# x and y stored tile by tile, a whole first tile per load, a third phase-table buffer, and copies spread over the program

### Which function is being tuned?

```python
x = x + 0.5 * SwiGLU_1(rmsnorm(x))               # D_MODEL 1024, D_FF 2816
q, k, v, u = split(rmsnorm(x) @ w_in)
A = sliding_window_attention(q, k, v)            # window 128, relative bias, sinks
B = s5_block(u, x0, ...)                         # 32 groups of 64 complex states, scan over tokens
x = x + concat(A, B) @ w_out
x = x + 0.5 * SwiGLU_2(rmsnorm(x))
y = rmsnorm(x)
# also returned: the last 128 keys and values, the last states, and for the samples
k_buf = concat(cache_k, k_new)[:, 4:]            # the caches moved on by four rows
v_buf = concat(cache_v, v_new)[:, 4:]
```

### Which lines change?

In DRAM and in SBUF, x and y change from [128, 8, 2112] to tile by tile, so that the 8 chunks of a tile lie behind one another on each partition. The first tile is loaded whole, in four pieces of two chunks (512 columns each, a row of 4 KB per partition), where before its first 256 columns came first, in rows of 1 KB, and then the others. The first norm and the first gate-up step are then over 512 columns. The first two weight loads wait for the second and the fourth of these pieces. Tiles 2, 3 and 4 are loaded at every fifth step rather than at every second. The DRAM-to-DRAM copies of the two caches (992 KB each) move from the setup to the last stage. The sine tables get a third output buffer, so a table waits for the store of the third one before it, not of the second.

```diff
-        self.din("xT", [128, KC, NT])
+        self.din("xT", [128, KC * NT])
...
         for p in range(4):
-            o, k0 = 256 * (p // 2), 4 * (p % 2)
-            tk = P.dma('sp', self.xT[:, k0:k0 + 4, o:o + 256], d["xT"][:, k0:k0 + 4, o:o + 256], self.slot("d_x0%d" % p),
-                       waits=tx[0:1] if p == 2 else [])
-            tx.append(tk)
+            tx.append(self.load_x(0, 2 * p, 2))
         self.feed = Feed(self.fring, self.weight_order())
-        self.feed.issue(waits=[tx[0]])
-        self.feed.issue(waits=[tx[2]])
+        self.feed.issue(waits=[tx[1]])
+        self.feed.issue(waits=[tx[3]])
         for p in range(2):
...
+            self.load_x(1, 4 * p, 4, [tx[3]])
         self.feed.issue(waits=[self.tok_x[(0, 1)]])
...
-        self.norm_now(0, 0, 6, 0, 256)
+        self.norm_now(0, 0, 6)
...
-        for st, h, us in self.ffn(0, 0, pre={1: self.second_quarter, 3: lambda: self.norm_now(0, 1, 7)}):
+        for st, h, us in self.ffn(0, 0, pre={2: lambda: self.norm_now(0, 1, 7)}):
             self.slot_no += 1
-            if self.slot_no % 2 == 0 and xrest:
-                self.load_rest(*xrest.pop(0))
+            if self.slot_no % 5 == 0 and xrest:
+                self.load_x(*xrest.pop(0), [self.h_read])
...
+        s0 = self.slot_no
         for st, h, us in self.ffn(1, 1, last=True):
...
+            if self.slot_no == s0 + 40:
+                s_cp = self.slot("d_cp")
+                P.dma('sp', d["ks"][:, 0:124, :], d["cK_nat"][:, 4:128, :], s_cp)
+                self.out_toks.append(P.dma('sp', d["vs"][:, 0:124, :], d["cV_nat"][:, 4:128, :], s_cp))
...
+    def xpart(self, ap, ti, k0, nk, o=0, n=None):
+
+        t0, nt = TT[ti]
+        n = nt if n is None else n
+        return ap[:, KC * t0 + k0 * nt:KC * t0 + (k0 + nk) * nt].rearrange("p (k n) -> p k n", k=nk)[:, :, o:o + n]
+
+    def load_x(self, ti, k0, nk, waits=()):
+        tk = self.P.dma('sp', self.xpart(self.xT[:, :], ti, k0, nk), self.xpart(self.dram["xT"], ti, k0, nk),
+                        self.slot("d_x%d%d" % (ti, k0)), waits=waits)
         for kc in range(k0, k0 + nk):
             self.tok_x[(kc, ti)] = tk
...
-                order = [(0, 0, 0, 256), (0, 0, 256, 256), (1, 0, 0, 512), (2, 0, 0, 512), (0, 1, 0, 512), (1, 1, 0, 512),
-                         (2, 1, 0, 512)] + order[6:]
+                order = [(0, 0), (1, 0), (2, 0), (0, 1), (1, 1), (2, 1)] + order[6:]
...
-        s_cp = self.slot("d_cp")
-        P.dma('sp', d["ks"][:, 0:124, :], d["cK_nat"][:, 4:128, :], s_cp)
-        self.out_toks.append(P.dma('sp', d["vs"][:, 0:124, :], d["cV_nat"][:, 4:128, :], s_cp))
...
-        out = [S[:, 1536 + 1024 * i:2560 + 1024 * i].rearrange("p (b a n) -> p b a n", b=2, a=2) for i in range(2)]
+        out = [S[:, 1280 + 1024 * i:2304 + 1024 * i].rearrange("p (b a n) -> p b a n", b=2, a=2) for i in range(3)]
...
         for it in range(8):
-            o, p = out[it % 2], ph[it % 2]
+            o, p = out[it % 3], ph[it % 2]
...
-            t_s = self.act(o[:, :, 1, :], p, AF.Sin, waits=[t, o_free[it % 2]], scale=self.sgc[:, 0:1])
+            t_s = self.act(o[:, :, 1, :], p, AF.Sin, waits=[t, o_free[it % 3]], scale=self.sgc[:, 0:1])
...
-            o_free[it % 2] = P.dma('sp', self.tabd[it], o, sl[it % 2], waits=[t_c, t_s])
+            o_free[it % 3] = P.dma('sp', self.tabd[it], o, sl[it % 3], waits=[t_c, t_s])
...
-        self.t_tabs = o_free[1]
+        self.t_tabs = list(o_free)
```

More of the change, by code:

```diff
@@ L230, in io @@
             self.din("wd%d" % f, [2, KC, 128, NJH, 128])
-        self.dout("yT", [128, KC, NT])
+        self.dout("yT", [128, KC * NT])
         self.din("win", [128, KC, 1280])
@@ L264, in alloc @@
         sb, nc, P = self.sb, self.nc, self.P
-        self.xT = sb("xT_s", [128, KC, NT], F32)
+        self.xT = sb("xT_s", [128, KC * NT], F32)
         self.hA = sb("hA_s", [128, KC * 1024], BF16)
@@ L349, in xs @@
     def xs(self, kc, ti):
-        t0, n = TT[ti]
-        return self.xT[:, kc, t0:t0 + n]
+        return self.xpart(self.xT[:, :], ti, kc, 1)[:, 0, :]
     def build(self):
@@ L364, in build @@
         for p in range(4):
-            o, k0 = 256 * (p // 2), 4 * (p % 2)
-            tk = P.dma('sp', self.xT[:, k0:k0 + 4, o:o + 256], d["xT"][:, k0:k0 + 4, o:o + 256], self.slot("d_x0%d" % p),
-                       waits=tx[0:1] if p == 2 else [])
-            tx.append(tk)
-        self.x_first = tx
+            tx.append(self.load_x(0, 2 * p, 2))
         self.feed = Feed(self.fring, self.weight_order())
-        self.feed.issue(waits=[tx[0]])
-        self.feed.issue(waits=[tx[2]])
+        self.feed.issue(waits=[tx[1]])
+        self.feed.issue(waits=[tx[3]])
         for p in range(2):
[L374 to L377, removed]
+            self.load_x(1, 4 * p, 4, [tx[3]])
         self.feed.issue(waits=[self.tok_x[(0, 1)]])
-        for kc in range(KC):
-            self.tok_x[(kc, 0)] = tx[kc // 4]
         sgen = self.setup_gen()
         next(sgen)
-        self.norm_now(0, 0, 6, 0, 256)
+        self.norm_now(0, 0, 6)
         xrest = [(ti, k0, 4) for ti in (2, 3) for k0 in (0, 4)] + [(4, 0, 8)]
@@ L501, in weight_order @@
         return items
[L503 to L507, removed]
+    def xpart(self, ap, ti, k0, nk, o=0, n=None):
[5 more added lines that the diff above has]
+                        self.slot("d_x%d%d" % (ti, k0)), waits=waits)
         for kc in range(k0, k0 + nk):
             self.tok_x[(kc, ti)] = tk
[L511 to L514, removed]
+        return tk
     def norm_now(self, gi, ti, bank, o=0, n=None):
@@ L573, in final_tile @@
         n = TT[ti][1] if n is None else n
-        t0 = TT[ti][0] + o
         sl = self.slot("d_out%d%d" % (ti, o))
@@ L580, in final_tile @@
                 if kc % 2 == 0:
-                    tk = self.P.dma('sp', self.dram["yT"][:, kc - 2:kc, t0:t0 + n], self.xT[:, kc - 2:kc, t0:t0 + n], sl,
+                    tk = self.P.dma('sp', self.xpart(self.dram["yT"], ti, kc - 2, 2, o, n), self.xpart(self.xT[:, :], ti, kc - 2, 2, o, n), sl,
                                     waits=[self.tok_x[(kc - 1, ti)]])
@@ L590, in ffn @@
             tok_a = {}
-            order = [(jj, ti, 0, TT[ti][1]) for jj in range(NJH) for ti in tiles]
+            order = [(jj, ti) for jj in range(NJH) for ti in tiles]
             if pre is not None and h == 0:
-                order = [(0, 0, 0, 256), (0, 0, 256, 256), (1, 0, 0, 512), (2, 0, 0, 512), (0, 1, 0, 512), (1, 1, 0, 512),
-                         (2, 1, 0, 512)] + order[6:]
-            left = {jj: sum(1 for e in order if e[0] == jj) for jj in range(NJH)}
+                order = [(0, 0), (1, 0), (2, 0), (0, 1), (1, 1), (2, 1)] + order[6:]
+            left = {jj: len(tiles) for jj in range(NJH)}
             wts = {}
-            for idx, (jj, ti, o, n) in enumerate(order):
+            for idx, (jj, ti) in enumerate(order):
                 if jj not in wts:
@@ L603, in ffn @@
                 wv4 = wv.rearrange("p (g k n) -> p g k n", g=2, k=KC)
+                n = TT[ti][1]
                 s = cnt % 2
@@ L607, in ffn @@
                 for kc in range(KC):
-                    t_g = self.mm(gps[:, :n], wv4[:, 0, kc, :], self.hs(kc, ti)[:, o:o + n], kc == 0, kc == KC - 1,
+                    t_g = self.mm(gps[:, :n], wv4[:, 0, kc, :], self.hs(kc, ti), kc == 0, kc == KC - 1,
                                   waits=([t_w] + self.psr[s] if kc == 0 else []) + [self.tok_h[(kc, ti)]], signal=(kc == KC - 1))
                 for kc in range(KC):
-                    t_u = self.mm(ups[:, :n], wv4[:, 1, kc, :], self.hs(kc, ti)[:, o:o + n], kc == 0, kc == KC - 1,
+                    t_u = self.mm(ups[:, :n], wv4[:, 1, kc, :], self.hs(kc, ti), kc == 0, kc == KC - 1,
                                   waits=(self.psr[2 + s] if kc == 0 else []), signal=(kc == KC - 1))
@@ L615, in ffn @@
                 self.psr[s] = [t_s]
-                t_a = self.tt(self.as_(jj, ti)[:, o:o + n], ups[:, :n], sg[:, :n], ALU.mult, waits=[t_s, t_u])
+                t_a = self.tt(self.as_(jj, ti), ups[:, :n], sg[:, :n], ALU.mult, waits=[t_s, t_u])
                 self.sg_rd[s] = [t_a]
@@ L920, in load_tab @@
             tab_tok[pr] = P.dma('sp', tab[b], self.tabd[pr // 2][:, pr % 2, :, :], tab_sl[b],
-                                waits=tab_rd[b] + [self.t_tabs])
+                                waits=tab_rd[b] + self.t_tabs)
         load_tab(0)
@@ L1553, in tabs_gen @@
         P = self.P
-        S = self.hB[:, 0:8192].bitcast(F32)
+        S = self.hB[:, :].bitcast(F32)
         jota = S[:, 0:256].bitcast(I32)
         ph = [S[:, 256 + 512 * i:768 + 512 * i].bitcast(I32).rearrange("p (b n) -> p b n", b=2) for i in range(2)]
-        j16, p16 = S[:, 1280:1296].bitcast(I32), S[:, 1296:1312].bitcast(I32)
-        out = [S[:, 1536 + 1024 * i:2560 + 1024 * i].rearrange("p (b a n) -> p b a n", b=2, a=2) for i in range(2)]
```

(14 more changed lines are left out.)

### What did one profiled run look like?

How to read it: one execution, slowest core, us unless ns; L and a number is a source line. 1 busy time by engine, 2 the same in 40 slices (tenths; PEclk the granted TensorE clock), 3 DMA queues, 4 the chain that set the end, 5 groups by cost and what they waited for, 6 DMA issues and landing times.

```text
span 1344.7 us, 21758 instructions; the slowest of 8 cores (1337.0 to 1344.7 us)
## 1 busy us (share of the span) xinstructions
PE 1246.0 (93%) x7798; PEld 588.6 (44%) x7798; DVE 676.5 (50%) x1439; ACT 394.9 (29%) x699; POOL 126.5 (9%) x210
## 2 busy tenths in 40 slices
PE   3866999998999999999989899999999899989997
PEld 1322444443545345444435443344444344444445
DVE  2535666555168538843353266568834453222235
ACT  3334321163222442223352113442233341101123
POOL 2111101011000000000110000000011000000000
PEclk9987999999999999999989999999999999999999
DMA  8594554348343334433483253344454267343413
GB/s 190 124 184 154 107 99 87 60 76 94 48 95 85 60 62 81 87 65 66 66 97 51 56 90 63 60 78 88 77 94 81 43 136 158 55 74 69 74 31 126
DMA packets 69960, 117.35 MB, mean 87 GB/s; under 512 B 26136, under 2 KB 36024, under 8 KB 69824
## 3 DMA queue, kind: packets, MB, share of 16 engines
q0 software_dynamic: 43632, 80.79, 38.4%
q1 hardware_dynamic: 26224, 35.18, 8.4%
HBM read 183.39 MB, written 15.37 MB: 148 GB/s over the span
## 4 chain that ended last, share of the span: by engine, by line
PE 77%; DVE 9%; issue 5%; ACT 4%; DMA 3%; SPq 1%; DVEq 0%; ACTq 0%; POOLq 0%
PE ps L204 70%; PE psy L204 6%; ACT L208 1%; DVE xT_s L214 1%; DMA wf<-wgu 1%; DVE hB_s L214 1%; ACT rt_s L208 1%; SPq L82 1%; DVE hA_s L211 1%; DMA scr_tab<-hB_s 1%; DVE mix_s L211 1%; DVE hA_s L214 1%; DVE mix_s L214 1%; DVE hB_s L211 1%; DVE aT_s L211 1%
## 5 line engine op out<-in xcount | busy, mean ns | idle before, releaser
L204 PE MATMUL ps<-hA_s,wf 128*128 128x512 bf16 (+1 forms) x1424 | 325.8, 388 | 40.9 <-ACT sg_s L208 21.6
L204 PE MATMUL ps<-hB_s,wf 128*128 128x512 bf16 (+1 forms) x2112 | 335.1, 319 | 7.8 <-ACT sg_s L208 3.3
L204 PE MATMUL ps<-aT_s,wf 128*128 128x512 bf16 (+2 forms) x1628 | 306.1, 343 | 11.5 <-DVE xT_s L214 9.3
L208 ACT ACTIVATE sg_s<-ps 128x512 f32<-128x512 f32 (+3 forms) x285 | 148.9, 535 | 556.5 <-PE ps L204 485.0
L211 DVE TENSOR_TENSOR aT_s<-ps,sg_s 128x512 bf16<-128x512 f32 (+2 forms) x221 | 130.2, 592 | 320.0 <-PE ps L204 226.4
L204 PEld LDWEIGHTS ps<-hB_s,wf 128*128 128x128 bf16 x2112 | 158.9, 98 | 180.5 <-issue 20.0
L204 PEld LDWEIGHTS ps<-hA_s,wf 128*128 128x128 bf16 x1424 | 140.9, 100 | 218.9 <-issue 65.6
L214 DVE SCALAR_TENSOR_TENSOR xT_s<-ps,xT_s 128x512 f32<-128x512 f32 (+2 forms) x208 | 117.9, 578 | 213.9 <-PE ps L204 213.5
L204 PEld LDWEIGHTS ps<-aT_s,wf 128*128 128x128 bf16 x1628 | 136.8, 98 | 170.6 <-issue 34.1
L82 POOL DMA_DIRECT2D wf<-wgu x88 | 47.0, 534 | 681.4 <-PE ps L204 619.1
L208 ACT ACTIVATE hB_s<-xT_s 128x512 bf16<-128x512 f32 (+2 forms) x104 | 47.1, 475 | 79.2 <-DVE xT_s L214 77.8
(11 more groups left out here) (171 smaller groups left out, 791.3 us busy)
## 6 DMA issues: line engine op xcount, KB each, us to landing
wf<-wgu POOLq DMA_DIRECT2D x88, 512.0 KB, 5.9
wf<-wd POOLq DMA_DIRECT2D x59, 352.0 KB, 4.5
xT_s<-xT SPq DMA_DIRECT2D x6, 1024.0 KB, 11.7
yT<-xT_s SPq DMA_DIRECT2D x12, 512.0 KB, 5.7
scr_tab<-hB_s SPq DMA_DIRECT2D x8, 512.0 KB, 3.9
hA_s<-scr_tab SPq DMA_DIRECT2D x16, 256.0 KB, 4.2
hB_s<-scr_tab SPq DMA_DIRECT2D x16, 256.0 KB, 3.9
wm_s<-wout POOLq DMA_DIRECT2D x12, 256.0 KB, 4.0
```

What stands on the lines that cost most here:

```text
L204: return self.P.op('pe', lambda e: e.matmul(out, lhsT, rhs, start=start, stop=stop, skip_group_check=skip), waits=waits, signal=signal)
L208: return self.P.op('act', lambda e: e.activation(out=out, in_=in_, func=func, **kw), waits=waits)
```

### How long did it take before?

| | |
|---|---|
| median of 3 runs | 1348.97 us |
| profiled execution: its own time | 1346.22 us |
| its span (core 0, the slowest; all cores 1337.0 to 1344.7) | 1344.7 us |
| TensorE busy, share of the span | 1246.0 us, 93% |
| VectorE, ScalarE, GpSimd busy | 50%, 29%, 9% |
| TensorE in the chain that ended last | 77% of the span |
| core 0, 0 to 50 us: TensorE busy, granted clock, rate of the DMA engines | 25.03 us, 0.99, 171 GB/s |
| core 0, 84 to 112 us: the same | 6.38 us, 0.67, 179 GB/s |
| other cores, 84 to 112 us: TensorE busy | 6.20 to 10.33 us |
| core 0, 120 to 140 us: TensorE | busy all 20.00 us with 94 matmuls, clock 1.00 |
| transfers that land, median: a 1 MB piece of x, a 512 KB sine table | 11.7 us, 3.9 us |

### What happened to the run time?

The edit hardly moved the run time (-0.45%).

The changed kernel takes 1342.12 us (median of 4 runs, 1341.68 to 1343.37), against 1348.03 us for the kernel before in 4 runs beside it. The ratio is 0.9955, with a 95% interval of 0.994 to 0.997. So it is faster by 5.9 us, where 22 were forecast.

The account below looks back on a forecast made before the run. It took TensorE's own stream, left alone by the change, as most of the span, and counted its standstills: 1349 − 17 (hole) − 5 (start) = 1327 us, with 0 to 1 us lost to the late copies; range 1315 to 1341.

Parts of the forecast that it names:

- the copies in the last stage: Last stage: the moved cache copies meet weight loads with two chunks of slack, 0 to 1 us lost.
- the hole near 100 us: TensorE's 21.62 us wait at 90 to 112 us: 0 to 8 us stays, about 17 us comes back, some as clock.
- the start: Loads in 4 KB rows bring tile 1 and the third weights 5 to 8 us earlier; counted as 5 us gained.
- argument on the third table buffer: Sine tables: ScalarE's wait falls on the fourth table, 7 us later; TensorE runs dry near 97 us instead of 90.
- The slower case: First tile and weights arrive 10 us later while scattered reads hold the hole open: about 1356 us; chance of slower 0.04.

### Why was the prediction wrong?

It forecast 1327 us, 22 us faster; 5.9 us came. The direction was right, the size was not. In the means of the cores some 16 us are missing: about 7 by the copies in the last stage, 6 at the hole near 100 us and 5 on the way, while the start gave 2 more than forecast.

- **What failed: the copies in the last stage.** The prediction said that they "meet weight loads with two chunks of slack: 0 to 1 us lost". It did not put a length to the slack, nor to what the copies would do to a load. Two chunks are about 14.7 us (TensorE takes 7.37 us for one). On every core three weight loads of 512 KB went out while the copies were in flight; they took 18.6 us in the mean (the same three 7.9 in the kernel before), so TensorE waited 3.7 to 8.0 us for weights, 5.8 in the mean. In the 5 us after that wait its granted clock was 0.52 to 0.69 on the eight cores (the 1.2 GHz level for part of it), and 1.00 again behind them. Wait and clock together cost 7.8 us in the mean of the cores between 1123 and 1171 us. In the time of the slowest core, with the copies left out the kernel stands at 0.9876 of the time before, with them at 0.9955: they cost 0.8%, 10.7 us. This is the main cause of the small gain; without them the time, about 1332 us, would have been inside the range.
- **Why they cost it, first: where they run.** The prediction took the place in the program for the place in time. The copies carry no wait, and SyncE issued them at 1104 us on the slowest core, 66 us before TensorE reached that step, amid output stores and two streams of weight loads. With a wait that kept them back until 1141 us (on the slowest core of that run) the ratio was 0.9917, but on five cores TensorE still waited 1.2 to 6.9 us for weights.
- **Second: how they are cut.** The copies move in packets of 63,488 bytes that keep a DMA engine for about 4.3 us each, against 0.32 us for a 4 KB packet of weights. With the same bytes at the same place in packets of 1 KB over all engines, those three weight loads took 12.6 us, no core waited for a weight load, and the ratio was 0.9887, near that of the kernel without copies. Rows of 2 KB, which went out almost one packet at a time, gave 9.8 us and 0.988. So cutting the copies up takes the loss away, without moving them. Whether it does so by the size of the packets or by the slower pace that came with it (38 and 130 us for both copies instead of 17 to 23) is not told apart. The Trainium skill, "DMA: Bandwidth & Descriptors", section "Queues, rings and completion order", says that an engine serves its queues in turn, a whole packet at a time. The two durations above fit that, but the traces name no engine for a packet, so the turns themselves are not shown here.
- **The hole near 100 us: right in kind, smaller in size.** The prediction said that the copies ahead of the table store made it, that 0 to 8 us would stay, and that 17 us would come back. In the mean of the cores TensorE's wait went from 20.5 to 9.3 us and 11.2 us came back. Moving the copies alone, in the kernel before, took the wait to 8.9 us; putting them back into the changed kernel took it to 22.5. So the move made the gain, as the prediction argued. Its argument on the third table buffer, that it puts the wait off by 7 us, held for half at most: with two buffers the wait was 12.9 us, 3.6 more, and the time the same within its interval. The prediction had also added the start to the hole as if they were apart: it put TensorE's running dry at 97 us, as if nothing ahead of it became earlier, and the landing of the store at 96 to 102. On core 0 TensorE was 11.9 us earlier at 74 us, but the scattered reads went out only 3.7 us earlier (74.8 us for 78.5); TensorE ran dry at 90.4 us and the store landed at 100.0, as forecast.
- **The start: right in size, mostly not for the reason given.** The prediction counted 5 us, because loads in 4 KB rows should bring tile 1 and the third weights 5 to 8 us earlier; measured are 7.2 us at 74 us. But in the mean of the cores the second half of tile 1 landed at 26.9 us instead of 28.7, and the third weights at 32.0 instead of 33.9: 2 us, not 5 to 8 (on core 0, whose rows the prediction read, 3.9 and 4.2 us). What came 6.4 us earlier is ScalarE's start on the norm of tile 1, at 28.0 us instead of 34.4 (on core 0 it was 9.8 us). In the kernel before, tile 1 lay there for 5.7 us while a second norm, of the other 256 columns of the first tile, and the steps behind it were done first; with the first tile whole that norm is gone. So the 5 us are in good part luck; no run separates the parts. The gain is also uneven: 8.7 to 11.9 us on cores 0, 3, 5 and 6, whose first weights landed at 19.3 to 19.8 us before, and 2.2 to 5.9 us on the others, where they landed at 15.0 to 15.3; what made those four late is open. ScalarE's first work on tile 1, on core 0 before and on core 5 after:

```profile
37.20 2.18 ACT L208 ACTIVATE hA_s<-xT_s 128x512 bf16<-128x512 f32 x4
...
28.45 2.18 ACT L208 ACTIVATE hA_s<-xT_s 128x512 bf16<-128x512 f32 x4
```

- **Not foreseen: small losses on the way.** Between 129 and 154 us 3.3 us are given back. A setup input lands late there: ScalarE waits 0.8 to 4.3 us for it on seven cores, and TensorE behind it up to 2.5 us. With the later loads of x at every second step again that wait of ScalarE is 1.2 us at most and the stretch loses 1.7 us, so the spread loads explain about half of it; the rest is open. Another 1.6 us go between 154 and 1123 us; six kernels that are alike there lose 0.4 to 1.9 us.
- **The slower case did not come.** It had the whole first tile arrive 10 us later. In the mean of the cores the first tile was whole at 11.9 us instead of 15.3. (Its 1356 us is 3 us less than 1349 + 10, and the prediction doesn't say why.)

The sum of the means: 7.2 + 11.2 - 3.3 - 1.6 - 7.8 = 5.7 us, close to the 5.9 us between the medians of the runs.

### What carries over to other kernels?

A transfer without a wait runs when its queue comes to it, not when the compute engines do: look up in the trace when it was issued, and what else moves then. Slack is a time: here two chunks were 14.7 us, to be held against how long a load takes beside the new transfer (18.6 us), not alone (7.9 us). A background copy in small rows left the loads with a deadline fast enough here, and it did not matter how slow the copy itself became, 38 or 130 us, as long as nothing waited for it. Two gains in one chain need not add up: an earlier start moved TensorE earlier against transfers that moved less. And a forecast that comes out right, like that of the start, still has to be checked for its reason.

### What did the runs show of the hardware?

- A 63,488-byte packet of a DRAM-to-DRAM copy took 4.1 to 5.2 us of a DMA engine in the changed kernel (medians of the cores), and 2.8 to 5.5 us when issued later; a 2 KB packet took 0.084 us and one of 1 KB 0.046 us. Per byte the small packets were no slower.
- Copies over 31 x 16 rows ran almost one packet at a time, at most two in flight for both copies, 130 us in all; over 16 x 31 rows 17 to 19 packets were in flight at most and both copies through in about 38 us, amid the same stores and weight loads. The Trainium skill, "DMA: Bandwidth & Descriptors", section "Why a DMA increments its semaphore by 16 and not by 1", has the number of engines as the largest number up to 16 that divides the slowest dimension of both sides; for 31 that is one engine, for 16 all of them. The traces agree, with the packets in flight just given.
- Three 512 KB weight loads beside the copies took 18.6 us with packets of 63,488 bytes (copies through in 17 to 23 us), 12.6 us with 1 KB (38 us), 9.8 us with 2 KB (130 us) and 7.2 us without copies, each the mean of the same three on eight cores.
- TensorE's granted clock was 1.00 up to a wait of 3.7 to 8.0 us for weights, and 0.52 to 0.69 in the 5 us after it, on all eight cores.
- The small rows cost no time that these runs resolve: 0.988 and 0.9887 against 0.9876 without the copies.
